# Delta-net layers: triangular inverses by 32x32 diagonal blocks on VectorE over a scratch in memory, block solves on TensorE for two pairs of heads at a time

## The diff under test

The level-wise inversion and its masks go. A first stage runs over the four pairs: projections, convolutions, products, and NM, AQ, VB, N, QK of every pair are kept. The 32x32 diagonal blocks of NM are written to a scratch in memory and read back with one block per partition, 64 blocks for two pairs; VectorE inverts them by columns in 118 dependent operations on 64 partitions for two pairs (`multiply` and `add`, odd and even columns apart), put between its other work. GpSimd turns the blocks of one direction before and after. The inverses go through memory again into the block diagonal tile ET. In the second stage (`phase_c`) TensorE reduces NM with the block inverses and solves in four steps of 32 rows for two pairs at a time; the solved rows are copied by ScalarE (one direction) and VectorE (the other). The decay masks move from VectorE to GpSimd. The loops over pairs are unrolled, and the output projection is put into the same block. Weights of the next experts are loaded at other points, since the buffers hold the pairs' tiles. The diff is cut; loads, tile addresses and the unchanged arithmetic of the second stage are left out.

```diff
-        self.MASK = sb("MASK", [P, LEVELS * 6 * P], U8)
+        self.BLK = sb("BLK", [P, 1344])
+        self.blocks = [nc.dram_tensor(f"diagonal_{n}", (P, 1024), F32, kind="Internal").ap() for n in ("in", "out")]
...
+            def write_blocks(p):
+                wait(sp, "nm_ready", 2 * p + 2)
+                for b in range(NB):
+                    src = T["NM"][p].rearrange("p (m n) -> p m n", m=SYS)[blk(b), :, blk(b)]
+                    dst = k.blocks[0]
+                    first = 64 * (p // 2) + 4 * (p % 2) + b
+                    sp.dma_start(bass.AP(dst.tensor, first * 1024, [[BLK, BLK], [8192, SYS], [1, BLK]]), src) \
+                      .then_inc(s["blocks_out"].h, 16)
+            def read_blocks(d):
+                wait(sp, "blocks_out", 64 * (2 * d + 2))
+                for tile, lo in ((T["LB"], 64 * d), (T["BLK"], 64 * d + 32)):
+                    sp.dma_start(tile[lo:lo + 32, :], k.blocks[0][lo:lo + 32, :]).then_inc(s["blocks_in"].h, 16)
+            def write_inverse(d):
+                wait(sp, "solved", d + 1)
+                sp.dma_start(k.blocks[1][64 * d + 32:64 * d + 64, :], T["LB"][64 * d + 32:64 * d + 64, :]).then_inc(s["inverse_out"].h, 16)
+                wait(sp, "blocks_turned", 1 + d)
+                sp.dma_start(k.blocks[1][64 * d:64 * d + 32, :], T["BLK"][64 * d:64 * d + 32, :]).then_inc(s["inverse_out"].h, 16)
+            def read_inverse(d):
+                wait(sp, "inverse_out", 32 * d + 32)
+                if d == 0:
+                    wait(sp, "blocks_zero", 1)
+                for b in range(NB):
+                    dst = T["ET"][:, 2048 * d:2048 * d + 2048].rearrange("p (u n) -> p u n", u=2 * SYS)[blk(b), :, blk(b)]
+                    src = k.blocks[1]
+                    sp.dma_start(dst, bass.AP(src.tensor, (64 * d + b) * 1024, [[BLK, BLK], [4096, 2 * SYS], [1, BLK]])) \
+                      .then_inc(s["inverse_in"].h, 16)
...
+            write_blocks(0)
+            write_blocks(1)
+            read_blocks(0)
+            write_blocks(2)
+            write_inverse(0)
+            read_inverse(0)
+            write_blocks(3)
+            read_blocks(1)
+            wait(sp, "proj_done1", PAIRS)
+            load_gate_up_half(k, sp, layer, 0, k.WGU[0], gate_up_loaded(k, "", 0), 0)
+            write_inverse(1)
+            read_inverse(1)
...
+            def turn_in(d):
+                wait(pool, "blocks_in", 32 * d + 32)
+                part = slice(64 * d + 32, 64 * d + 64)
+                nc.gpsimd.tensor_copy(T["LB"][part, :].rearrange("p (i j) -> p i j", i=BLK), turn(T["BLK"][part, :])) \
+                    .then_inc(s["turned_in"].h, 1)
...
-                for l in range(1, LEVELS):
-                        wait(pe, "x_ready", p, 2 * LV, 2 * l - 1 + r)
-                        for n in group(r):
-                            last = nc.tensor.matmul(k.bank[3 * r][:, n % 4 * 64:n % 4 * 64 + 64], mm(T["MT"], n), picked_one(T["X"], n, l, 0), start=True, stop=True)
...
-                        if l < LV:
-                            for n in group(r):
-                                last = nc.tensor.matmul(k.bank[3 * r + 1][:, n % 4 * 64:n % 4 * 64 + 64], mm(T["XT"], n), picked_one(T["D"], n, l, 0), start=True, stop=True)
-                            last.then_inc(s["p1_done"].h, 1)
-                        for n in group(r):
-                            last = nc.tensor.matmul(k.bank[3 * r + 2][:, n % 4 * 64:n % 4 * 64 + 64], mm(T["D"], n), picked_one(T["XT"], n, l, 1), start=True, stop=True)
...
+            def phase_a(p):
+                late = project_head(k, pe, p + 1, 1) if p + 1 < PAIRS else []
+                early = project_head(k, pe, p + 2, 0) if p + 2 < PAIRS else []
+                def fill(pieces, count):
                     for _ in range(count):
                         if pieces:
                             pieces.pop(0)()
+                fill(late or z, 3)
                 for x in range(2):
+                    wait(pe, "norm_ready", 2 * p + x + 1)
+                    if x == 1:
+                        wait(pe, "dd_ready", 2 * p + 1)
                     for part in range(2):
                         for c in range(NT):
+                            last = nc.tensor.transpose(k.bank[2 + x][:, part * SEQ + c * P:part * SEQ + (c + 1) * P], n_of(p, x, part, c), k.ident)
+                    last.then_inc(s["nt_done"].h, 1)
+                fill(late or z, 1)
                 for x in range(2):
+                    wait(pe, "nt_ready", 2 * p + x + 1)
                     for c in range(NT):
+                        nc.tensor.matmul(mm(k.bank[x], c), qk(p, x, 1, c), qk(p, x, 1, c), start=True, stop=True)
+                        last = nc.tensor.matmul(mm(k.bank[x], 2 + c), qk(p, x, 1, c), qk(p, x, 0, c), start=True, stop=True)
+                    last.then_inc(s["kk_done"].h, 1)
+                if p + 1 < PAIRS:
+                    fill(late, 6)
+                    fill(early or z, 6)
+                    front(p + 1)
...
+            def solve_second(d, second, fillers):
+                for r in range(2):
+                    if second:
+                        wait(pe, "r_ready", 2 * d + r + 1)
+                        wait(pe, f"y_ready{r}", 8 * d + 4)
+                    elif d == 0:
+                        wait(pe, "nm_ready", 2 * PAIRS)
+                        wait(pe, "aq_ready", 2 * PAIRS)
+                        wait(pe, "vb_ready", PAIRS)
+                    else:
+                        wait(pe, f"y_ready{r}", 8 * d)
+                    for i, pp, x in FOUR:
+                        p, m = 2 * d + pp, problem(r, x, second)
+                        last = nc.tensor.matmul(mm(k.bank[r], i), inverse(p, m), mm(T["VB"][p], m), start=(i == 0), stop=(i == 3),
+                                                skip_group_check=True)
+                    last.then_inc(s[f"y_done{r}"].h, 1)
+                if fillers:
+                    fillers.pop(0)()
+                for step in range(1, NB):
                     for r in range(2):
-                        wait(pe, "x_ready", p, 2 * LV, 2 * l - 1 + r)
-                        for n in group(r):
-                            last = nc.tensor.matmul(k.bank[3 * r][:, n % 4 * 64:n % 4 * 64 + 64], mm(T["MT"], n), picked_one(T["X"], n, l, 0), start=True, stop=True)
-                        last.then_inc(s["t1_done"].h, 1)
-                    fill(gate, 2 if l > 4 else 1)
+                        wait(pe, f"y_ready{r}", 8 * d + 4 * second + step)
+                        if step == 1:
+                            wait(pe, f"ap_ready{r}", 2 * d + 1 + second)
+                        for i, pp, x in FOUR:
+                            m = problem(r, x, second)
+                            b = block_at(r, step)
+                            last = nc.tensor.matmul(mm(k.bank[r], i)[blk(b), :], mm(T["NM"][2 * d + pp], m)[:, blk(b)],
+                                                    mm(solution(d, second, r), i), start=False, stop=True, skip_group_check=True)
+                        last.then_inc(s[f"y_done{r}"].h, 1)
...
+            def phase_c(d):
+                wait(pe, "inverse_in", 64 * d + 64)
+                wait(pe, "y_zero", d + 1)
+                def first_reduce():
+                    reduce(d, False, 0)()
+                    reduce(d, False, 1)()
+                solve_second(d, False, [first_reduce, reduce(d, True, 0), reduce(d, True, 1)])
...
+                def multiply(j, odd, n, m):
+                    def go():
+                        if n > 1:
+                            wait(dve, "solve", SOLVE_STEPS * d + at[("add", j - 1, odd if j - 1 > odd else 0)])
+                        rows = BLK - 1 - j
+                        out = T["part"][odd][part, 0:rows * m].rearrange("p (i c) -> p i c", i=rows)
+                        nc.vector.tensor_tensor(out, bc(X[:, j + 1:BLK, j], 2, m), bc(X[:, j, odd:j:2], 1, rows), ALU.mult) \
+                            .then_inc(s["solve"].h, 1)
+                    return go
+                def add(j, odd, n, m):
+                    def go():
+                        wait(dve, "solve", SOLVE_STEPS * d + at[("multiply", j, odd)])
+                        rows = BLK - 1 - j
+                        out = X[:, j + 1:BLK, odd:j:2]
+                        nc.vector.tensor_tensor(out, out, T["part"][odd][part, 0:rows * m].rearrange("p (i c) -> p i c", i=rows), ALU.add) \
+                            .then_inc(s["solve"].h, 1)
+                    return go
                 def begin():
-                    if not (isinstance(f, int) and f == 0):
-                        dve.wait_ge(s["front_chain"].h, s["front_chain"].at(base))
-                    nc.vector.tensor_copy(T["own_taps"], T["taps"].rearrange("p (i h) -> p i h", h=GH)[:, :, bass.ds(f, 1)]
-                                          .rearrange("p i o -> p (i o)")).then_inc(s["front_chain"].h, 1)
```

(311 more changed lines are left out.)

681 lines of the change are left out of this document (284 added, 397 removed).

## The computation

```python
m = jnp.where(strict, kk * gamma, 0.0) * beta[..., :, None]
tri = m + jnp.eye(c, dtype=F32)
rhs = jnp.concatenate([v * beta[..., None], k * (beta * jnp.exp(G))[..., None]], axis=-1)
sol = lax.linalg.triangular_solve(tri, rhs, left_side=True, lower=True, unit_diagonal=True)
u, w = sol[..., :dv], sol[..., dv:]
...
def step(state, inp):
    v_new = u_c - jnp.einsum("bhck,bhkv->bhcv", w_c, state)
    o_c = jnp.einsum("bhck,bhkv->bhcv", qd_c, state) + jnp.einsum("bhts,bhsv->bhtv", aqk_c, v_new)
    state = state * d_c[..., None, None] + jnp.einsum("bhck,bhcv->bhkv", kd_c, v_new)
```

## Where the time went without the edit

| what | value |
|---|---|
| median of 3 runs | 2068.55 us (2060.39 to 2073.16) |
| the profiled execution: own time, span | 2056.44 us, 2054.7 us |
| busy in the span: TensorE, VectorE, ScalarE, GpSimd | 1912.3, 641.1, 381.9, 16.4 us |
| 100 to 150 us (inside the first delta-net layer): TensorE, VectorE, ScalarE, DMA share | 48.43, 26.51, 15.70 us, 0.11 |
| 450 to 500 us (experts): TensorE, DMA share | 50.00 us, 1.05 |
| a load of a_w_in of 512 KB in pieces of 512 bytes, issue to landing | 6.0 us |
| the cast of the masks on VectorE, first delta-net layer | 5.7 us |

### Profiler output for the unedited kernel

One profiled execution on the slowest core, in us unless ns is written; L12 is line 12 of the kernel. 1 busy time (PEld: TensorE's weight loads), 2 busy tenths in 40 slices (PEclk: granted clock), 3 DMA queues, 4 the chain that ended last, 5 costly groups with the idle time before them and its releaser, 6 DMA issues. The chain is left out here.

```text
span 2054.7 us, 25137 instructions
## 1 busy us (share of the span) xinstructions
PE 1912.3 (93%) x10195; PEld 1184.1 (58%) x10195; DVE 641.1 (31%) x1728; ACT 381.9 (19%) x947; POOL 16.4 (1%) x20
## 2 busy tenths in 40 slices
PE   6999988899998989999989899998899988999996
PEld 5899977443444754444436444444799978444442
DVE  0745652211112252111123311112556563211112
ACT  1332232110111231110110201001322332111111
POOL 0000000000000000000000000000000000000000
PEclk8999998999999999999999999999999999999999
DMA  6411403599994806899967699992502213599993
GB/s 168 154 31 31 164 9 135 214 367 395 391 370 168 308 18 257 332 394 392 373 261 274 228 393 394 391 359 66 175 6 61 98 67 107 193 366 393 393 372 120
DMA packets 239667, 482.36 MB, mean 235 GB/s; under 512 B 11689, under 2 KB 64537, under 8 KB 239562
## 3 DMA queue, kind: packets, MB, share of 16 engines
q1 hardware_dynamic: 239562, 480.88, 63.9%
HBM read 479.77 MB, written 1.08 MB: 234 GB/s over the span
## 5 line engine op out<-in xcount | busy, mean ns | idle before, releaser
L557 PE MATMUL bank<-WGU,SC 128*64 128x512 f32 x1536 | 339.2, 594 | 2.7 <-ACT SC L605 2.7
L557 PEld LDWEIGHTS bank<-WGU,SC 128*64 128x64 f32 x1536 | 107.7, 137 | 210.9 <-issue 207.4
L1404 PE MATMUL bank<-XT,M 128*128 128x256 f32 x768 | 181.9, 391 | 25.6 <-ACT WD L1659 9.9
L639 DVE COPY XT<-bank 64x512 f32<-64x512 f32 x128 | 88.1, 688 | 280.9 <-PE bank L587 280.0
L1404 PEld LDWEIGHTS bank<-XT,M 128*128 128x128 f32 x768 | 147.2, 197 | 47.8 <-issue 25.5
L633 DVE TENSOR_TENSOR SC<-SC,bank 128x256 f32<-128x256 f32 x64 | 27.0, 421 | 437.7 <-ACT SC L610 437.7
L587 PE MATMUL bank<-WD,SC 128*64 128x512 f32 x640 | 145.9, 598 | 4.8 <-DVE XT L639 4.8
L542 PEld LDWEIGHTS bank<-SC,X 128*128 128x128 f32 x1024 | 119.2, 192 | 35.2 <-issue 22.7
L542 PE MATMUL bank<-SC,X 128*128 128x128 f32 x1024 | 128.5, 279 | 8.5 <-DVE SC L628 5.8
L598 PE MATMUL bank<-XT,SC 128*128 128x512 f32 x256 | 118.4, 605 | 5.9 <-DVE XT L639 5.9
L610 ACT ACTIVATE SC<-bank 128x256 f32<-128x256 f32 x64 | 24.6, 384 | 504.2 <-PE bank L557 504.2
(11 more groups left out here) (244 smaller groups left out, 2051.4 us busy)
## 6 DMA issues: line engine op xcount, KB each, us to landing
WGU<-moe_w_gate SPq DMA_DIRECT2D x96, 1024.0 KB, 12.4
WGU<-moe_w_up SPq DMA_DIRECT2D x96, 1024.0 KB, 14.0
WD<-moe_w_down SPq DMA_DIRECT2D x40, 2048.0 KB, 13.0
M<-moe_w_down SPq DMA_DIRECT2D x24, 2048.0 KB, 16.6
M<-moe_w_gate SPq DMA_DIRECT2D x32, 1024.0 KB, 14.0
M<-moe_w_up SPq DMA_DIRECT2D x32, 1024.0 KB, 14.2
M<-a_w_in SPq DMA_DIRECT2D x48, 512.0 KB, 6.0
WGU<-a_w_in SPq DMA_DIRECT2D x2, 4096.0 KB, 16.0
```

The source lines that it names most:

```text
L557: last = k.nc.tensor.matmul(k.bank[6][64 * c:64 * c + 64, :], self.T["XG"][:, kk, 64 * b:64 * b + 64], weights[:, kk, :, 256 * c:256 * c + ...
L639: last = self.k.nc.vector.tensor_copy(self.T["Y"][64 * b:64 * b + 64, 512 * c:512 * c + 512], self.k.bank[7][64 * c:64 * c + 64, :])
L1404: last = k.nc.tensor.matmul(out, T["WH"][x][:, c, part, :], k.XT[:, c, :], start=(c == 0), stop=(c == NC - 1))
```

## A guess before measuring

TensorE was taken to bound the two delta-net layers; each falls from 272 to 227 us, 90 us for two, plus some 5 us once for the mask, so about 2064 us gives 1970 us, range 1915 to 2035 us.

## Measured

The edit saved 8.1% of the run time.

The kernel after took 1900.78 us (1898.89 to 1901.13), the one before 2067.74 us (2060.39 to 2073.16): ratio 0.9193, 95% interval 0.9163 to 0.9222, 167 us less. The profiled executions took 2056.44 and 1901.13 us, so the traces have 155 us of it to show. The forecast was 1970 us, range 1915 to 2035 us.

What follows compares the result with a forecast made beforehand.

Steps and rivals of the forecast that it cites:

- the sum for the new layer: Each delta-net layer: 115 + 15 + 80 + 12 + 5 = 227 us against 272, 45 us less.
- first stage, undisturbed: Projections, transposes, products and gate projection of four pairs in a delta-net layer: about 115 us, bound by TensorE.
- two block solves, undisturbed: Solves for two pairs each: about 120 products, 31 us, with copies between dependent steps 40 us, twice 80 us.
- delay by the inversion, first stage and solves: VectorE inversion, shared with convolutions, delays the first stage's second half and the first block solve by about 15 us.
- wait before the second solve: Trips through memory around the inversion, exposed before the second block solve: about 12 us.
- tail: Last term of the new delta-net layer's sum: some 5 us.
- The estimate for its length: Inversion on VectorE for two pairs: 118 small dependent operations at 0.22 us, 26 us an inversion.
- Steps of 0.5 us: Slower VectorE steps, small pieces landing in 10 us and more: near 2110 us; slower by over 1% given 0.07.
- The 5 us that it took off once: The mask's load and cast go: some 5 us less, once for the kernel.

## Looking back

### Why the forecast had the mechanism and not the size

**The main cause of the gain is the TensorE work of the levels,** the six doubling steps by which the old kernel inverted, and which the change removes. It was 138 us busy in each of the two delta-net layers. With half of these products left out of the kernel before, TensorE was busy for 99 us less and the kernel took 1969.2 us, 97 us less. With products of the same number and shape put back into the kernel after, free of any chain, it took 2099.44 us instead of 1900.78, and was slower than before. The profiles agree: in the kernel before TensorE was busy 146.78 of the 150 us from 100 to 250 us, and after 78 us are gone from each layer.

```profile
100.00:250.00 150.00, 146.78 (x1067) 138.93 (x1067) 84.37 (x263) 42.38 (x115) 4.05 (x4) 1.00 0.20 65
```

(Stretch before; us busy of TensorE, its weight loads, VectorE, ScalarE, GpSimd; then the granted clock, DMA share and GB/s.) The forecast put the bound there too, and that step held.

**The new order is a second cause.** With five of six levels left out of the old loop and nothing in their place the time was 1913.98 us, and there TensorE waited 28.6 us of a layer for the convolution of the next pair, which the levels had covered. The new kernel without its inversion steps took 1823.78 us, 90 us less, although it has 43 us of block solve products in a layer. Its unrolled first stage, in which two heads' projections stand over each convolution, has no such wait; with the inversion steps it has one of 4.4 us. The two runs differ in more than the order, so the 90 us are no measure of it. The forecast gave the order no term of its own. The order was not run alone with the old levels, so its share of the 167 us was not measured.

**The step that failed is the sum for the new layer.** The forecast was 1970 us, with a range from 1915 us. It put 227 us where the old took 272.5 us (from 73.2 us to the transposes of the output). The trace shows 197.8 us. For two layers that is 58 us of the 69 us by which the forecast was too high. Term by term, with the run that left the inversion steps out to tell them apart:

| term | forecast | measured |
|---|---|---|
| first stage, undisturbed | 115 | 100.0 |
| two block solves, undisturbed | 80 | 28.1 + 29.9 |
| delay by the inversion, first stage and solves | 15 | 10.6 + 12.7 + 1.8 |
| wait before the second solve | 12 | 14.6 |
| tail | 5 | 0 |

The block solves were mis-sized most, by 22 us. The forecast put the products of one at 31 us, from 1.05 us for four of them that stand alone, and added 9 us for the copies between. In a row eight products took 1.95 us, and in the run without the inversion steps TensorE was busy 26.62 us of the 28 us of the first solve:

```profile
173.00:201.00 28.00, 26.62 (x240) 24.46 (x239) 12.80 (x25) 8.33 (x14) 8.12 (x6) 1.00 0.23 72
```

So the copies cost 1.4 us there and not 9: two directions alternate in two banks (TensorE writes one while the other is copied), and the reducing products fill what is left. The first stage was 15 us too long in the forecast, which counted four pairs of 28.7 us. Three of them took 27.8 us each (transposes at 66.99 and 94.75 us), 3 us less in all. The last took 23 us in the run without the inversion steps, 6 us less. And the count began at 73.2 us, when the first pair had been running for 6 us. The tail is not there: TensorE was idle for 4.15 us before the transposes of the output in the old kernel, and not at all in the new one, where they stand in one block with the solves. Behind it, the old kernel had 8.1 us from the transposes to the output projection and the new one 4.3 us, since half of the transposes now stand within the projection, and since the granted clock was 0.50 in the old kernel from 345 to 350 us and 1.00 in the new one from 271 to 275 us.

**The cost of the inversion was forecast too low, which hid a part of this.** The estimate for its length held: 0.22 us a step and 26 us an inversion, against 59.0 + 51.1 us for four inversions, 27.5 us each.

```profile
L1966 DVE TENSOR_TENSOR BLK<-LN 64x120 f32<-64x120 f32 (+27 forms) x236 | 59.0, 281 | 22.1 <-POOL LN L1562 21.6
L1975 DVE TENSOR_TENSOR LN<-LN,BLK 64x120 f32<-64x120 f32 (+27 forms) x236 | 51.1, 256 | 0.3
```

But with these steps left out the kernel took 1823.78 us, 77 us less. The forecast had 27 us a layer for the inversion with its trips through memory; it is 38.6 us (output projection at 236.7 instead of 275.3 us). The forecast gave its 12 us before the second solve to the trips alone. In the trace the wait of 14.6 us is 6.6 us of VectorE's last steps and then 8.0 us of the way back, with GpSimd's turn of the blocks. The timeline after, VectorE's last operation of the second inversion, the turn, the last write, the reads, and the first product with the inverses:

```profile
231.25 0.09 DVE L2001 MEMSET LN<- 64x32 f32 x1
...
231.46 1.92 POOL L1569 COPY BLK<-LN 32x1024 f32<-32x1024 f32 x1 [35.96 <-DVE LN L2001]
233.41 0.33 SPq L1498 DMA_DIRECT2D diagonal_out<-BLK  x1
235.35 2.11 SPq L1508 DMA_DIRECT2D WD<-diagonal_out  x4
...
239.25 3.78 PE L1693 MATMUL bank<-M,WD 128*128 128x128 f32 x16 [14.64 <-DMA WD<-diagonal_out]
```

On the way out VectorE had been idle for 10.9 us, until 189.96 us, before the second inversion could start. A single transfer is short: 32 KB of 128-byte pieces landed after 1.6 us, the inverses after 2.2 us (medians of 130 to 220 us), where the forecast argued from 6.0 us for a load of 512 KB. With the steps gone, no product waited for an inverse, since the trips alone end while TensorE has other work. So the 77 us are what steps and trips cost in a row, and not the steps by themselves.

**The rest.** Steps of 0.5 us, the forecast's way to a slower kernel, did not come. The 5 us that it took off once for the load and cast of the masks are not seen ahead of the first pair: its transposes start at 65.8 us before and at 67.0 us after. The experts kept their length, as forecast. Of the 167 us, 11 us lie between the median of before and its profiled execution (2056.44 us); no trace shows them, and they stay open.

### What to carry to other kernels

When one engine is near 100% busy in a stretch, count the work that leaves it, then add up the new path with the overlap that its program order allows: the copies beside two alternating banks cost 1.4 us of a block solve of 28 us here, not 9. Work put on an idle engine is free only until its result, or something behind it in that engine's queue, is wanted: leaving out 110 us of inversion steps on VectorE gave 77 us. And a wait that work covered for others appears when it goes, as the 28.6 us for the convolution did.

### What the runs showed of the hardware

A GpSimd operation that reads two tiles holds up VectorE operations of two tiles for as long as it runs. The timelines of the kernel after, VectorE and then GpSimd:

```profile
191.43 0.34 DVE L1966 TENSOR_TENSOR BLK<-LN 64x54 f32<-64x54 f32 x2
191.69 1.44 DVE L1975 TENSOR_TENSOR LN<-LN,BLK 64x54 f32<-64x54 f32 x2
193.05 2.52 DVE L1966 TENSOR_TENSOR BLK<-LN 64x78 f32<-64x78 f32 x2
```

```profile
189.92 1.80 POOL L1597 MEMSET WGU<- 128x2048 f32 x1
191.80 1.26 POOL L1576 TENSOR_TENSOR WGU<-WGU,SC 128x512 f32<-128x512 f32 x1
193.02 2.48 POOL L1576 TENSOR_TENSOR LN<-LN,SC 128x512 f32<-128x512 f32 x2
```

Beside the memset, which reads nothing, two steps take 0.34 us; beside the products 1.44 and 2.52 us. The Trainium skill, SBUF — State Buffer, section "Who interferes with whom", states this: a VectorE instruction with two inputs in SBUF contends with a GpSimd instruction that reads SBUF, not with one that only writes it. The trace agrees. The first operation of a convolution, which reads one tile and a column of factors, is held as well: 24 of the 48 took 0.853 us on average, and 0.347 us with GpSimd's products moved to VectorE.

The granted clock was 0.50 from 184 to 188 us and from 239 to 243 us, the level of 1.2 GHz, after TensorE had waited 4.2 and 14.6 us; there 16 product instructions took 3.79 and 3.78 us, and 1.95 us at 212.5 us, at the clock of 1.00. The stretches after (columns as above, the clock is the number behind GpSimd's):

```profile
184.00:188.00 4.00, 4.00 (x20) 4.00 (x21) 0.00 (x0) 0.57 (x1) 0.08 (x1) 0.50 0.47 115
...
212.00:225.00 13.00, 10.97 (x102) 9.83 (x100) 12.34 (x47) 2.31 (x4) 0.00 (x0) 1.00 0.01 2
...
239.00:243.00 4.00, 3.75 (x17) 3.76 (x18) 0.00 (x0) 0.57 (x1) 0.00 (x0) 0.50 0.85 318
```

So each wait cost at least 1.8 us more than itself. The Trainium skill, TensorE: Matmul & The Clock Gate, section "What's actually happening", says that the idle state is the throttled one and that activity releases it; the rows agree.
